# Two operations fewer per attention finish, a fused scale-and-add per 128 columns, and a block search stepped over four tiles

## The diff under test

`finish_a`: outside the compressed units of the later two query groups, the row sum is multiplied by a reciprocal of the gate, which is computed once for all gates, and one reciprocal then gives gate over row sum. For the selected and window branches, four `scalar_tensor_tensor` of 128 columns each multiply by that and add the accumulated branches, in place of a multiplication over 512 columns into `TMPA` and an addition over 512 columns. The accumulator tile is released by the last of the four. `search` goes through its steps for all four tiles in one call, in one place of the order. Several small tiles move into the tile `U`, in part where `TMPA` was.

```diff
@@ merge, and the table of places
         if f0 + i in TOPK_AT:
-            o.add("topk", *TOPK_AT[f0 + i])
+            o.add("topk", TOPK_AT[f0 + i])
...
         NBT_AT[_w.steps[0].f - 3] = _u
-        for _i in range(4):
-            TOPK_AT[_u.steps[0].f + LA + 2 + 3 * _i] = (_u, _i)
+        TOPK_AT[_u.steps[0].f + LA + 4] = _u
@@ alloc
-    p.TMPA = U[:, 4096:5120].bitcast(F32).rearrange("p (t d) -> p t d", t=4)
...
-    p.SC2 = sb("sc2", [128, 32], F32)
-    p.M8 = sb("m8", [128, 8], F32)
-    p.M8b = sb("m8b", [128, 8], F32)
+    p.SC2 = U[:, 4096:4352].bitcast(F32).rearrange("p (t j) -> p t j", t=4)
+    p.RGATES = U[:, 4352:5120].bitcast(F32).rearrange("p (t c) -> p t c", t=NT)
+    p.M8 = U[:, 8192:8256].bitcast(F32).rearrange("p (t j) -> p t j", t=4)
+    p.M8b = U[:, 8256:8320].bitcast(F32).rearrange("p (t j) -> p t j", t=4)
@@ finish_a
+        psel = u.br == 0 and u.Q >= 2
+        at = (slice(4 * u.Q, 4 * u.Q + 4), u.h * 3 + u.br)
         e.wait_ge(p.pe_pv, u.steps[-1].f + 1)
         e.wait_ge(p.dve_fin, nf)
-        e.tensor_scalar(out=p.RD[:, 0:4], in0=pv4[:, :, 128], scalar1=TINY, scalar2=None, op0=ALU.max).then_inc(p.dve_fin, 1)
-        e.wait_ge(p.dve_fin, nf + 1)
-        e.reciprocal(out=p.RD2[:, 0:4], in_=p.RD[:, 0:4]).then_inc(p.dve_fin, 1)
-        e.wait_ge(p.dve_fin, nf + 2)
-        e.tensor_tensor(out=p.GW[:], in0=p.RD2[:, 0:4], in1=p.GATES[:, 4 * u.Q:4 * u.Q + 4, u.h * 3 + u.br],
-                        op=ALU.mult).then_inc(p.dve_fin, 1)
-        nf += 3
+        if psel:
...
+        else:
+            e.scalar_tensor_tensor(out=p.RD[:, 0:4], in0=pv4[:, :, 128], scalar=TINY, in1=p.RGATES[:, at[0], at[1]],
+                                   op0=ALU.max, op1=ALU.mult).then_inc(p.dve_fin, 1)
+            e.wait_ge(p.dve_fin, nf + 1)
+            e.reciprocal(out=p.GW[:], in_=p.RD[:, 0:4]).then_inc(p.dve_fin, 1)
+            nf += 2
...
         else:
-            e.tensor_tensor(out=p.TMPA, in0=pv4[:, :, 0:128], in1=gw, op=ALU.mult).then_inc(p.dve_pvfree, 1)
-            e.wait_ge(p.dve_pvfree, u.fin)
             if u.br == 1:
                 o = p.QYA[:, u.h, u.Q * 512:(u.Q + 1) * 512].rearrange("p (t d) -> p t d", t=4)
             else:
                 o = p.ACC[u.g]
-            e.tensor_tensor(out=o, in0=p.TMPA, in1=p.ACC[u.g], op=ALU.add).then_inc(p.dve_fin, 1)
-            nf += 1
+            for t in range(4):
+                i = e.scalar_tensor_tensor(out=o[:, t, :], in0=pv4[:, t, 0:128], scalar=p.GW[:, t:t + 1],
+                                           in1=p.ACC[u.g][:, t, :], op0=ALU.mult, op1=ALU.add)
+            i.then_inc(p.dve_pvfree, 1)
+            e.wait_ge(p.dve_pvfree, u.fin)
@@ search
-    def search(u, i):
+    def search(u):
...
-        e.max(out=p.M8[:], in_=p.SCO[:, i, :]).then_inc(p.dve_fin, 1)
-        e.wait_ge(p.dve_fin, nf + 1)
-        e.match_replace(out=p.SC2[:], in_to_replace=p.M8[:], in_values=p.SCO[:, i, :], imm_value=-2.0
-                        ).then_inc(p.dve_fin, 1)
-        e.wait_ge(p.dve_fin, nf + 2)
-        e.max(out=p.M8b[:], in_=p.SC2[:]).then_inc(p.dve_fin, 1)
-        e.wait_ge(p.dve_fin, nf + 3)
+        for i in range(4):
+            e.max(out=p.M8[:, i, :], in_=p.SCO[:, i, :]).then_inc(p.dve_fin, 1)
+        for i in range(4):
+            e.wait_ge(p.dve_fin, nf + 1 + i)
+            e.match_replace(out=p.SC2[:, i, :], in_to_replace=p.M8[:, i, :], in_values=p.SCO[:, i, :], imm_value=-2.0
+                            ).then_inc(p.dve_fin, 1)
+        for i in range(4):
+            e.wait_ge(p.dve_fin, nf + 5 + i)
+            e.max(out=p.M8b[:, i, :], in_=p.SC2[:, i, :]).then_inc(p.dve_fin, 1)
         if u.sel >= 1:
             e.wait_ge(p.pe_nbt, u.sel)
...
+        for i in range(4):
+            e.wait_ge(p.dve_fin, nf + 9 + i)
+            e.tensor_scalar(out=p.NB[:, i, :], in0=p.SCO[:, i, :], scalar1=p.M8b[:, i, 7:8], scalar2=NEGBIG,
+                            op0=ALU.is_lt, op1=ALU.mult).then_inc(p.dve_nb, 1)
+        nf += 12
+        e.wait_ge(p.dve_nb, 4 * u.sel + 4)
@@ dve_program, at the start of the first attention stage
             e.wait_ge(p.dve_gate, 1)
+            e.wait_ge(p.pe_hid, 4)
+            e.tensor_scalar(out=p.RGATES, in0=p.GATES[:], scalar1=TINY, scalar2=None, op0=ALU.max
+                            ).then_inc(p.dve_gate, 1)
+            e.wait_ge(p.dve_gate, 2)
+            e.reciprocal(out=p.RGATES, in_=p.RGATES).then_inc(p.dve_gate, 1)
+            e.wait_ge(p.dve_gate, 3)
```

More of the change, by code:

```diff
@@ L1231, in finish_a @@
         pv4 = p.PVT[u.pair][:].rearrange("p (t c) -> p t c", t=4)
+        psel = u.br == 0 and u.Q >= 2
+        at = (slice(4 * u.Q, 4 * u.Q + 4), u.h * 3 + u.br)
         e.wait_ge(p.pe_pv, u.steps[-1].f + 1)
         e.wait_ge(p.dve_fin, nf)
-        e.tensor_scalar(out=p.RD[:, 0:4], in0=pv4[:, :, 128], scalar1=TINY, scalar2=None, op0=ALU.max).then_inc(p.dve_fin, 1)
-        e.wait_ge(p.dve_fin, nf + 1)
-        e.reciprocal(out=p.RD2[:, 0:4], in_=p.RD[:, 0:4]).then_inc(p.dve_fin, 1)
-        e.wait_ge(p.dve_fin, nf + 2)
-        e.tensor_tensor(out=p.GW[:], in0=p.RD2[:, 0:4], in1=p.GATES[:, 4 * u.Q:4 * u.Q + 4, u.h * 3 + u.br],
-                        op=ALU.mult).then_inc(p.dve_fin, 1)
-        nf += 3
+        if psel:
+            e.tensor_scalar(out=p.RD[:, 0:4], in0=pv4[:, :, 128], scalar1=TINY, scalar2=None, op0=ALU.max
+                            ).then_inc(p.dve_fin, 1)
+            e.wait_ge(p.dve_fin, nf + 1)
+            e.reciprocal(out=p.RD2[:, 0:4], in_=p.RD[:, 0:4]).then_inc(p.dve_fin, 1)
+            e.wait_ge(p.dve_fin, nf + 2)
+            e.tensor_tensor(out=p.GW[:], in0=p.RD2[:, 0:4], in1=p.GATES[:, at[0], at[1]], op=ALU.mult
+                            ).then_inc(p.dve_fin, 1)
+            nf += 3
+        else:
+            e.scalar_tensor_tensor(out=p.RD[:, 0:4], in0=pv4[:, :, 128], scalar=TINY, in1=p.RGATES[:, at[0], at[1]],
+                                   op0=ALU.max, op1=ALU.mult).then_inc(p.dve_fin, 1)
+            e.wait_ge(p.dve_fin, nf + 1)
+            e.reciprocal(out=p.GW[:], in_=p.RD[:, 0:4]).then_inc(p.dve_fin, 1)
+            nf += 2
         e.wait_ge(p.dve_fin, nf)
-        gw = bc_last(p.GW[:], 128)
-        rd = bc_last(p.RD2[:, 0:4], 32)
-        psel = u.br == 0 and u.Q >= 2
         if u.br == 0:
-            i = e.tensor_tensor(out=p.ACC[u.g], in0=pv4[:, :, 0:128], in1=gw, op=ALU.mult)
+            i = e.tensor_tensor(out=p.ACC[u.g], in0=pv4[:, :, 0:128], in1=bc_last(p.GW[:], 128), op=ALU.mult)
             if not psel:
@@ L1253, in finish_a @@
                 e.wait_ge(p.dve_fin, nf)
-                e.tensor_tensor(out=(p.PSEL if u.g == 0 else p.TMPS)[:], in0=pv4[:, :, 129:161], in1=rd,
-                                op=ALU.mult).then_inc(p.dve_pvfree, 1)
+                e.tensor_tensor(out=(p.PSEL if u.g == 0 else p.TMPS)[:], in0=pv4[:, :, 129:161],
+                                in1=bc_last(p.RD2[:, 0:4], 32), op=ALU.mult).then_inc(p.dve_pvfree, 1)
                 e.wait_ge(p.dve_pvfree, u.fin)
@@ L1278, in finish_a @@
             nf += 1
-    def search(u, i):
+    def search(u):
         nonlocal nf
         e.wait_ge(p.dve_fin, nf)
-        e.max(out=p.M8[:], in_=p.SCO[:, i, :]).then_inc(p.dve_fin, 1)
-        e.wait_ge(p.dve_fin, nf + 1)
-        e.match_replace(out=p.SC2[:], in_to_replace=p.M8[:], in_values=p.SCO[:, i, :], imm_value=-2.0
-                        ).then_inc(p.dve_fin, 1)
-        e.wait_ge(p.dve_fin, nf + 2)
-        e.max(out=p.M8b[:], in_=p.SC2[:]).then_inc(p.dve_fin, 1)
-        e.wait_ge(p.dve_fin, nf + 3)
-        nf += 3
+        for i in range(4):
[3 more added lines that the diff above has]
+            e.match_replace(out=p.SC2[:, i, :], in_to_replace=p.M8[:, i, :], in_values=p.SCO[:, i, :], imm_value=-2.0
+                            ).then_inc(p.dve_fin, 1)
+        for i in range(4):
+            e.wait_ge(p.dve_fin, nf + 5 + i)
+            e.max(out=p.M8b[:, i, :], in_=p.SC2[:, i, :]).then_inc(p.dve_fin, 1)
         if u.sel >= 1:
             e.wait_ge(p.pe_nbt, u.sel)
-        e.tensor_scalar(out=p.NB[:, i, :], in0=p.SCO[:, i, :], scalar1=p.M8b[:, 7:8], scalar2=NEGBIG,
-                        op0=ALU.is_lt, op1=ALU.mult).then_inc(p.dve_nb, 1)
-        e.wait_ge(p.dve_nb, 4 * u.sel + i + 1)
+        for i in range(4):
[4 more added lines that the diff above has]
+        e.wait_ge(p.dve_nb, 4 * u.sel + 4)
     def finish_b(u):
@@ L1348, in dve_program @@
         if kind == "topk":
-            search(it[1], it[2])
+            search(it[1])
     m = 0
```

## The program it belongs to

```python
D_MODEL = 2048; BATCH = 8; SEQ = 2048; TINY = 1e-30
HEAD_DIM_A = 128; N_HEADS_A = 8; N_KV_A = 2; SEL_BLOCK = 64; SEL_TOPK = 16

def _masked_softmax(s, mask, sink=None):
    ...
    return e / jnp.maximum(denom, TINY)

def _select_blocks(p_cmp, S):
    ...
    p_sel = jnp.einsum('bkgsc,cj->bksj', p_cmp, jnp.asarray(overlap, jnp.float32))
    ...
    forced = (j == 0) | (j == cur) | (j == cur - 1)
    valid = j * SEL_BLOCK <= t
    score = jnp.where(forced, FORCE_SCORE, jnp.where(valid, p_sel, -1.0))
    _, idx = lax.top_k(score, min(SEL_TOPK, n_sel))
    return idx

def reference(x, w_in, ...):
        ...
        h = _rmsnorm(x, norm_g[l])
        proj = h @ w_in[l]
        ...
        o_cmp, p_cmp = _compressed_attention(qa, kc, vc)
        sel_idx = _select_blocks(p_cmp, S)
        o_sel = _selected_attention(qa, ksa_roped, vsa, sel_idx)
        o_win = _banded_attention(qa, kwa_roped, vwa, WIN_A)
        gates = jax.nn.sigmoid(ga.astype(jnp.float32)).reshape(B, S, N_KV_A, GROUP_A, 3)
        o_a = gates[..., 0:1] * o_cmp + gates[..., 1:2] * o_sel + gates[..., 2:3] * o_win
        y_a = o_a.reshape(B, S, WIDTH_A) * jax.nn.silu(za)
        ...
        x = x + jnp.concatenate([y_a, y_b], axis=-1) @ w_out[l]
    return _rmsnorm(x, final_g)
```

## Baseline

| | before |
|---|---|
| median of 3 runs | 1453.15 us |
| lowest run | 1451.28 us |
| profiled execution's own time | 1451.7 us |
| its span, slowest core | 1450.7 us |
| granted TensorE clock, mean of that core | 0.97 |
| TensorE matmul busy | 1299.7 us (90%), 8854 matmuls |
| VectorE busy | 652.6 us (45%), 1553 instructions |
| ScalarE busy | 589.9 us (41%), 1104 instructions |
| chain that ended last | TensorE 77%, VectorE 10%, issue 6%, DMA 4%, ScalarE 3% |

### Profiler output for the unedited kernel

How to read it: one execution, slowest core, us unless ns; L and a number is a source line. 1 busy time by engine, 2 the same in 40 slices (tenths; PEclk the granted TensorE clock), 3 DMA queues, 4 the chain that set the end, 5 groups by cost and what they waited for, 6 DMA issues and landing times.

```text
span 1450.7 us, 29190 instructions; the slowest of 8 cores (1444.4 to 1450.7 us)
## 1 busy us (share of the span) xinstructions
PE 1299.7 (90%) x8854; PEld 693.6 (48%) x8854; DVE 652.6 (45%) x1553; ACT 589.9 (41%) x1104; POOL 242.0 (17%) x562
## 2 busy tenths in 40 slices
PE   2799999789899898798989998977979999999997
PEld 1355556445455455565545544433434444444443
DVE  1445453555545435665352354644533332434333
ACT  3556421445455455575556413523632221211111
POOL 0000000222212103342121002623610000000000
PEclk9899999889999999999999999999999999999998
DMA  8748176200020003001200123003005098343332
GB/s 185 201 106 203 35 121 101 56 9 19 12 45 12 12 7 58 14 14 31 40 1 1 23 51 69 10 5 59 2 1 116 11 141 169 132 159 147 143 145 87
DMA packets 37585, 99.99 MB, mean 69 GB/s; under 512 B 12480, under 2 KB 27200, under 8 KB 27584
## 3 DMA queue, kind: packets, MB, share of 16 engines
q0 software_dynamic: 10992, 36.93, 15.9%
q1 hardware_dynamic: 26448, 61.19, 12.9%
HBM read 118.26 MB, written 16.78 MB: 93 GB/s over the span
## 4 chain that ended last, share of the span: by engine, by line
PE 77%; DVE 10%; issue 6%; DMA 4%; ACT 3%; DVEq 1%; ACTq 0%; POOL 0%; SPq 0%; POOLq 0%
PE bk L835 28%; PE pvt L1023 15%; PE sc L835 15%; PE sc L896 5%; PE pvt L922 5%; PE sc L899 3%; DMA KV<-x 2%; PE bk L846 2%; ACT px L1127 2%; DVE ta L1179 1%; DMA R<-w_big 1%; DVE U L1261 1%; PE pvt L861 1%; DVE tb L1217 1%; ACT ta L1063 1%
## 5 line engine op out<-in xcount | busy, mean ns | idle before, releaser
L835 PE MATMUL bk<-R,HT 128*128 128x512 bf16 (+1 forms) x1968 | 475.7, 377 | 54.9 <-DVE tb L1184 30.2
L1127 ACT ACTIVATE px<-sc 128x512 bf16<-128x512 f32 (+4 forms) x576 | 279.2, 499 | 237.2 <-PE sc L896 119.9
L835 PEld LDWEIGHTS bk<-R,HT 128*128 128x128 bf16 x1968 | 186.8, 100 | 242.5 <-issue 94.4
L896 PE MATMUL sc<-QYA,KV 128*128 128x512 bf16 (+3 forms) x544 | 180.2, 333 | 20.8 <-ACT px L1127 16.8
L835 PE MATMUL sc<-R,HT 128*128 128x512 bf16 x848 | 195.8, 385 | 0.2 <-issue 0.2
L922 PE MATMUL pvt<-KV,px 128*128 128x129 bf16 x1648 | 183.0, 222 | 6.9 <-DVE U L1246 5.1
L922 PEld LDWEIGHTS pvt<-KV,px 128*128 128x128 bf16 x1648 | 128.3, 98 | 91.3 <-issue 16.9
L794 POOL TENSOR_SCALAR_AFFINE_SELECT px<-px 128x128 bf16<-128x128 bf16 x256 | 82.6, 330 | 271.1 <-ACT px L1127 267.2
L835 PEld LDWEIGHTS sc<-R,HT 128*128 128x128 bf16 x848 | 81.9, 99 | 91.5 <-issue 5.8
L1179 DVE TENSOR_TENSOR ta<-bk,rt 128x512 f32<-128x512 f32 (+2 forms) x80 | 44.5, 556 | 150.4 <-PE bk L835 149.0
L1023 PE MATMUL pvt<-HT,QYA 128*128 128x512 bf16 x384 | 90.7, 379 | 0.0
(11 more groups left out here) (154 smaller groups left out, 1492.8 us busy)
## 6 DMA issues: line engine op xcount, KB each, us to landing
R<-w_big POOLq DMA_DIRECT2D x20, 1024.0 KB, 14.5
KV<-x SPq DMA_DIRECT2D x19, 1024.0 KB, 6.1
R<-x SPq DMA_DIRECT2D x8, 1024.0 KB, 5.0
out<-KV SPq DMA_DIRECT2D x8, 1024.0 KB, 3.9
out<-R SPq DMA_DIRECT2D x8, 1024.0 KB, 4.0
rt<-ropeA SPq DMA_DIRECT2D x64, 96.0 KB, 2.9
HT<-w_out POOLq DMA_DIRECT2D x6, 1024.0 KB, 13.4
QYA<-x SPq DMA_DIRECT2D x5, 1024.0 KB, 7.3
```

What stands on the lines that cost most here:

```text
L835: i = e.matmul(p.BK[b.bank][:, 0:b.w], lhsT=p.HT[:, kc, b.tt * 128:(b.tt + 1) * 128], rhs=w_[:, kc, :], start=(kc == 0), stop=(kc == 15))
L896: i = e.matmul(bank[:, s.lo:s.hi], lhsT=p.KA[u.k][:, u.br - 1, s.kt * 128:(s.kt + 1) * 128], rhs=qs, start=True, stop=not biased, skip_gro ...
L1127: e.activation(out=p.PX[s.f % NPX][0:rows, s.lo:s.hi], in_=p.BK[s.f % 2][0:rows, s.lo:s.hi], func=ACTF.Exp, scale=1.0 / math.sqrt(128.0)). ...
```

## On the chip

Run time went down by 1.4%.

The changed kernel took 1431.88 us (median of 4 runs, 1431.58 to 1431.96), the kernel before 1452.22 us on the same chip (median of 4 runs, three of them 1450.70 to 1453.15). The ratio is 0.9861, with a 95% interval of 0.9849 to 0.9874: faster by 1.4%, about 20 us. Ratios here leave out executions in which one die ran with a lower clock, whatever the kernel.

The account below looks back on a forecast made before the run. The prediction took TensorE to bound the first attention stage, with VectorE reaching it only through waits. From 1453 us it took 6 us for rotary waits and 3 us for others, and added 1 us for the search: 1445 us, range 1436 to 1453.

Parts of the forecast that it names:

- The main cause: First attention stage: TensorE waits for VectorE; about 19 us and a few more for accumulators is nearly all a quicker VectorE can return.
- 6 + 3 - 1: Whole kernel: 6 us less waiting for rotary blocks, 3 us less in other waits, 1 us added for the search.
- the sum over waits: First attention stage: the gain priced wait by wait, 1453 - 6 - 3 + 1 = 1445 us.
- 13 waits for rotary blocks: First attention stage: VectorE reaches late rotary blocks up to 0.9 us sooner, at most 12 us, likelier 6 us.
- other waits: TensorE's waits for VectorE other than those for rotary blocks give 3 us.
- the search's burst: Block search: sixteen instructions, about 3 us, four times in the run, can delay a finish or rotary block; adds 1 us.
- 0.88 us for each of 64 finishes: Long-branch finishes: VectorE's next work starts at 1.34 us instead of 2.22 us, 56 us of VectorE's time in all.
- 0.1 us sooner: Long-branch finishes: the accumulator is released at about 1.42 us instead of 1.51 us.
- 6 + 3 out of 60: Nearly all of 60 us saved on VectorE lies off the critical path; rotary waits give 6 us, other waits 3 us.
- pieces that don't overlap: Strongest way to end slower: accumulators released some 0.3 us later, bursts stalling TensorE about 1.5 us each; 1459 us.
- The bursts: Block search in one burst, four times in the run; in the slower case each stalls TensorE by about 1.5 us.

## Looking back

### Why the prediction was right or wrong

The forecast was 1445 us (1436 to 1453), the kernel took 1431.88 us. The direction was right and the 2% was not reached, but the gain was 20 us and not 8.

**The main cause** is the one that was named: TensorE waited less for VectorE in the first attention stage. On the slowest core before, these waits fell from 31.2 to 18.3 us, 12.9 of 19.9 us; in the median over the cores they fell from 30.9 to 18.6 us while the stage fell from 563.8 to 550.3 us. It was not the fused pieces that did it. With the shorter head alone (two small steps in place of three, 0.27 us off 80 finishes) that stage took 554.4 us; with the search alone in one call 558.2 us; with the four pieces alone 565.8 us. Waits went from 30.9 to 21.5, 26.0 and 29.6 us in these three.

**Where the 12 us are that the forecast was short by**, on that core: the forecast had 8 us of waiting (6 + 3 - 1) and 12.9 us went, 5 us more. It had no term for TensorE's clock, which gave 4.2 us in the first attention stage, and none for the second, which gave 4.7 us. The rest of the kernel took 1.8 us longer.

**The step that failed first** is the sum over waits: 13 waits for rotary blocks at up to 0.9 us, likelier 6 us, other waits 3 us, and 1 us lost to the search's burst. The 6 us for rotary work came out (15.1 to 8.3 us, 6.8 us), though not by 0.9 us each: a finish lets a rotary block start only 0.24 us sooner, and the search had its part in it. The other terms were mis-sized. The search was booked as a cost of 1 us for its burst of 3 us; it takes 2.1 to 2.2 us in place of four times 1.3 us, since its independent instructions overlap, and alone it brought 5.6 us of stage A: before, a rotary block had stood behind a finish and two tile searches, and TensorE had waited 4.4 us for it. Waits for accumulators, gate block and search fell by 6.1 us (3.2, 1.6 and 1.3 us), not 3 us. A wait behind a queue of several finishes shrinks by the gain of all of them: one passage in which finishes follow each other went from 78.7 to 73.2 us at equal matmul time and full clock.

**What a finish saves was mis-sized too**, in the other direction. The forecast had 0.88 us for each of 64 finishes, from pieces that start 0.20 us apart and next work that starts before the last piece has ended. They start 0.26 us apart, and the diff has a wait for the last piece behind them: a rotary block starts 0.31 us behind its end. So a finish gives back 0.24 us in front of a rotary block and up to 0.48 us in front of another finish, and releases its accumulator 0.16 us later, not 0.1 us sooner. The 0.24 us is the head's 0.27 us less 0.03 us: with the pieces alone a rotary block started 0.03 us later than before. That two errors met in the sum is luck: some 21 us of VectorE's time in the long finishes (an estimate from these starts), 4 us in the short ones and 12 us in the searches gave 12.9 us of TensorE's, not 6 + 3 out of 60. The time does count by itself: with an operation put behind each of these releases, which holds the next rotary block back by 0.12 us and another finish by 0.38 us, the changed kernel's first attention stage went from 550.3 to 554.3 us, and TensorE's waits in it from 18.6 to 22.2 us.

**What the sum had no term for** is TensorE's clock. On that core the same matmuls took 4.2 us less in the first attention stage, because the granted clock stood at 1.2 GHz for 30.7 instead of 44.4 us. One of these stretches lasted 6.8 us where TensorE had waited 4.4 us, and 3.4 us at the same place with a wait of 1.9 us; that the shorter waits made all of the difference is not shown. The slowest core before was one of two with such a long time at 1.2 GHz; on the others the matmuls gained about 1 us (3 us on one). And the second attention stage, in which nothing was changed, went from 327.9 to 323.2 us, with 9.5 instead of 17.1 us at 1.2 GHz. Most of that stage's gain has its own cause, shown by two runs: VectorE starts about 0.35 us late once in 128 of its instructions, where it isn't busy or waiting anyway, and in the kernel before one such pause fell into a run of rotary blocks that TensorE waits for anyway; its wait grew from 1.63 to 1.98 us and the clock fell. The kernel before with 68 waits added that wait for nothing, which only move the pauses, took 324.4 us for the stage in the median and 1449.48 us instead of 1452.62 us in all; the changed kernel with the pauses moved back took 326.9 us for it. A start 0.9 us later, without moving them, left it at 327.2 us. So about 3.5 of the 4.7 us are owed to the number of instructions that stand ahead of the stage, and not to what they do. The rest is not accounted for, and the one pause is not the only way to the longer stage: with the shorter head alone the pauses fell elsewhere, and other stretches at 1.2 GHz (16.5 us in sum) kept the stage at 327.1 us.

The Trainium skill, "TensorE: Matmul & The Clock Gate", Terms, puts the price of throttled time at that time multiplied by the share of pulses withheld, half of it here. For 7.6 us less at 1.2 GHz in the second attention stage that is an estimate of 3.8 us; the stage lost 4.7 us, of which 3.7 us in matmul time on core 5, so the trace agrees. In the first, 13.7 us less on that core make an estimate of 6.9 us, and its matmul time fell by 4.2 us: there TensorE was waiting in part of the time at 1.2 GHz (it was busy in 34.6 of the 44.4 us before and in 25.4 of the 30.7 us after).

The claim that the chance of a slower kernel lay in pieces that don't overlap was half right: they overlap less than assumed, the release does come later (0.43 us with the pieces alone, 0.16 us in the whole change), and alone they made the kernel no faster (0.9994, 0.9984 to 1.0004). The bursts did no harm.

What stays open: of the 4.2 us of clock in the first attention stage, the runs don't tell how much follows from the shorter waits and how much from where other pauses fell. Each part of the change moved the pauses within that stage too, and no run moved them there alone. That stage varies from 563.6 to 567.7 us over the cores of the kernel before, with 34.1 to 44.4 us at 1.2 GHz; the slowest core was one of the long ones and gained 17.0 us where the median gained 13.5 us. Nor was it tried why VectorE pauses, or what sets the later stretches at 1.2 GHz of the second stage.

### What to carry to other kernels

Where an engine off the critical path serves a queue in program order, don't price its saving wait by wait: look for the passages in which its work stands back to back and for the longest single wait, see what stood ahead in the queue, and add up what all of that gets shorter by. Splitting one wide operation into fused narrow ones must be priced with the narrow operation's own start-to-start time, with when the last of them releases what others wait for, and with any wait that the new order puts behind the last of them; taking a small dependent step out of a short chain, and stepping a chain over several independent tiles, was worth more here. And when a stage that wasn't touched changes its time, compare the granted clock and the single late starts ahead of each fall before looking for a cause in the code: moving a stream by 68 instructions was worth 3 us of this kernel, and the four fused pieces nothing.

### What the runs showed of the hardware

- VectorE's start was late by about 0.35 us (0.42 us behind a wait instruction instead of 0.07 us) at places 128 instructions apart in its stream, at the same number (59 of 128) in all eight kernels; it shows where VectorE isn't busy or waiting anyway (20 of 28 places in the kernel before). Adding 128 instructions ahead of a stage leaves the pattern in place, adding 68 moves it. That this is the loading of instructions was only argued. One thing speaks for it: the profile's instruction queue 14 moved pieces of 8 KB, and their number went with the length of VectorE's stream (61 pieces at 3409 and 3503 instructions, 62 at 3530 to 3631, 63 at 3691). The Trainium skill, "Runtime: NRT & Kernel Launch", Instruction fetch mechanics, says that an engine's instructions are refilled in blocks of 256 and that crossing a block is mostly hidden; here the pauses stand 128 apart and one of them was not hidden.
- 0.35 us more of waiting, once, was enough for the granted clock to fall to 1.2 GHz where TensorE was already waiting 1.6 us in each block (on 32 of 32 cores with the pause there, on none of 32 without). Moving the pause away made the stage 3.5 us shorter, moving it back 3.7 us longer.
- A fused operation with a scalar per partition over 128 columns of f32 from PSUM and SBUF starts 0.26 us behind its like (0.34 us each); a product with a broadcast operand over 128 columns from PSUM, 0.20 us (0.28 us each).
- Four MAX8 over 32 columns with no waits between them took 0.47 us together; alone one takes 0.20 us, and the next step of its chain starts 0.30 us after it.
